# DeltaNet heads: k stays unscaled, its length goes into decay rows made in each head and into column factors; the sum of the two outputs on VectorE, its squares on ScalarE

**Profile.** How to read it: one execution, slowest core, us unless ns; L and a number is a source line. 1 busy time by engine, 2 the same in 40 slices (tenths; PEclk the granted TensorE clock), 3 DMA queues, 4 the chain that set the end, 5 groups by cost and what they waited for, 6 DMA issues and landing times.

```text
span 2531.7 us, 39569 instructions
## 1 busy us (share of the span) xinstructions
PE 2379.4 (94%) x14398; PEld 1735.9 (69%) x14398; DVE 1001.7 (40%) x2052; ACT 934.6 (37%) x2443; POOL 289.1 (11%) x196
## 2 busy tenths in 40 slices
PE   6979999999999999999999999829999999999994
PEld 3455656566666656565655554429999999999994
DVE  2447574756657575744424422750001000100012
ACT  3154555546364555555421113312232222223212
POOL 0012220302121221201100000000100110101000
PEclk9989999999999999999999999859999999999997
DMA  9511212120211212021343312267887888688864
GB/s 330 217 47 36 67 26 77 26 63 15 59 44 37 67 36 67 1 77 36 127 159 108 114 69 100 81 220 240 289 298 253 269 291 299 233 289 289 288 226 159
DMA packets 196567, 362.53 MB, mean 143 GB/s; under 512 B 8922, under 2 KB 70311, under 8 KB 193355
## 3 DMA queue, kind: packets, MB, share of 16 engines
q1 hardware_dynamic: 190027, 341.77, 38.8%
q0 software_dynamic: 6400, 18.88, 3.0%
HBM read 319.97 MB, written 40.65 MB: 142 GB/s over the span
## 4 chain that ended last, share of the span: by engine, by line
PE 91%; DVE 4%; DMA 2%; ACT 1%; issue 1%; SPq 0%; POOL 0%; DVEq 0%; ACTq 0%; POOLq 0%
PE bank L610 32%; PE bank L2051 20%; PE bank L2065 10%; PE bank L1486 5%; PE bank L1731 5%; PE bank L796 3%; PE bank L1504 2%; PE bank L788 2%; PE bank L865 1%; PE bank L854 1%; PE bank L870 1%; PE bank L781 1%; PE bank L845 1%; PE bank L869 1%; DMA arena<-in_ada_w 1%
## 5 line engine op out<-in xcount | busy, mean ns | idle before, releaser
L610 PE MATMUL bank<-arena 128*128 128x512 f32 (+1 forms) x2496 | 927.8, 497 | 18.8 <-DMA arena<-in_w_in 16.4
L2051 PE MATMUL bank<-arena 128*128 128x144 f32 x4096 | 513.0, 286 | 5.1 <-ACT arena L2084 5.1
L2051 PEld LDWEIGHTS bank<-arena 128*128 128x128 f32 x4096 | 509.7, 190 | 5.3 <-ACT arena L2084 5.3
L610 PEld LDWEIGHTS bank<-arena 128*128 128x128 f32 x2496 | 375.1, 192 | 174.7 <-issue 171.7
L2133 DVE TENSOR_TENSOR arena<-arena,bank 128x144 f32<-128x144 f32 x128 | 38.9, 304 | 706.8 <-ACT arena L2092 706.8
L2065 PE MATMUL bank<-arena 128*128 128x144 f32 x2048 | 257.2, 286 | 0.7 <-DVE arena L2133 0.7
L2065 PEld LDWEIGHTS bank<-arena 128*128 128x128 f32 x2048 | 253.8, 189 | 1.9 <-DVE arena L2133 0.9
L796 PEld LDWEIGHTS bank<-arena 128*128 128x128 f16 x1296 | 98.3, 98 | 169.3 <-issue 156.2
L970 ACT ACTIVATE arena<-bank 128x384 f16<-128x384 f16 (+1 forms) x360 | 160.1, 496 | 139.7 <-PE bank L796 101.5
L2092 ACT ACTIVATE arena<-bank 128x144 f32<-128x144 f32 x128 | 37.3, 291 | 464.4 <-PE bank L2051 464.4
L641 ACT ACTIVATE arena<-bank 128x512 f32<-128x512 f32 (+1 forms) x156 | 76.7, 492 | 251.3 <-PE bank L610 251.0
(11 more groups left out here) (274 smaller groups left out, 2666.0 us busy)
## 6 DMA issues: line engine op xcount, KB each, us to landing
arena<-in_exp_w_gate SPq DMA_DIRECT2D x32, 2048.0 KB, 10.2
arena<-in_exp_w_up SPq DMA_DIRECT2D x32, 2048.0 KB, 15.7
arena<-in_exp_w_down SPq DMA_DIRECT2D x32, 2048.0 KB, 10.9
arena<-in_w_in SPq DMA_DIRECT2D x52, 512.0 KB, 5.2
arena<-in_ada_w SPq DMA_DIRECT2D x24, 1024.0 KB, 7.4
side_dram<-arena SPq DMA_DIRECT2D x20, 576.0 KB, 3.2
arena<-side_dram SPq DMA_DIRECT2D x20, 576.0 KB, 3.9
arena<-g_dram SPq DMA_DIRECT2D x16, 576.0 KB, 4.8
```

Source lines behind the costliest of these rows:

```text
L610: ins = nc.tensor.matmul(unit_bank(order, name)[:, 0:n], w[:, k, :], hT3[:, k, at:at + n], start=(k == 0), stop=(k == KD - 1))
L2051: last = nc.tensor.matmul(banks[3 + f % 2][:, m * CAP:(m + 1) * CAP], w_unit[2 * half + m][:, k, col:col + P], xsT[:, k, :], start=(k == 0 ...
```

**Old kernel.**

- median of 3 runs: 2535.82 us (2535.07 to 2535.94)
- profiled execution: 2533.46 us, span 2531.7 us, granted TensorE clock 0.973
- busy over the span: PE 2379.4 us (94%), DVE 1001.7 (40%), ACT 934.6 (37%), POOL 289.1 (11%)
- PE busy in 450 to 600 us, inside the heads: 149.29 of 150.00 us, at clock 1.00
- other engines, same 150 us: DVE 90.97, ACT 81.44, POOL 32.07 us
- decay rows spread over the partitions (`arena<-g_dram`): 4.8 us from issue to landing
- one head's differences of decays, one direction (L1058, DVE): 1.85 us
- Exp of both directions' decay tiles (L952, ACT): 2.23 us

**Computes.**

```python
def l2norm(x):
    return x * lax.rsqrt(jnp.sum(x * x, axis=-1, keepdims=True) + EPS)
...
def gated_delta_chunked(q, k, v, beta, g, s0):
    ...
    g = jnp.cumsum(g, axis=-1)
    strict = jnp.tril(jnp.ones((CHUNK, CHUNK), bool), -1)
    incl = jnp.tril(jnp.ones((CHUNK, CHUNK), bool))
    decay = jnp.exp(jnp.where(incl, g[..., :, None] - g[..., None, :], -jnp.inf))
    k_beta = k * beta[..., None]
    lmat = jnp.where(strict, jnp.einsum('bhnck,bhnsk->bhncs', k_beta, k) * decay, 0.0)
    a = lmat + jnp.eye(CHUNK, dtype=jnp.float32)
    rhs = jnp.concatenate([v * beta[..., None], k_beta * jnp.exp(g)[..., None]], axis=-1)
    sol = lax.linalg.triangular_solve(a, rhs, left_side=True, lower=True, unit_diagonal=True)
    u, w = sol[..., :DV], sol[..., DV:]
    attn = jnp.einsum('bhnck,bhnsk->bhncs', q, k) * decay
    q_dec = q * jnp.exp(g)[..., None]
    k_dec = k * jnp.exp(g[..., -1:] - g)[..., None]
    d_last = jnp.exp(g[..., -1])
    ...
    def step(S, inp):
        u_c, w_c, q_c, k_c, attn_c, d_c = inp
        v_new = u_c - jnp.einsum('bhck,bhkv->bhcv', w_c, S)
        o_c = (jnp.einsum('bhck,bhkv->bhcv', q_c, S)
               + jnp.einsum('bhcs,bhsv->bhcv', attn_c, v_new))
        S = S * d_c[..., None, None] + jnp.einsum('bhck,bhcv->bhkv', k_c, v_new)
        return S, o_c
...
def deltanet_mixer(proj, conv_w, a_log, dt_bias, onorm_g, s0_f, s0_b):
    ...
    qkv = jax.nn.silu(short_conv(proj[..., OFF_Q:OFF_G], conv_w)).astype(jnp.float32)
    ...
    q = l2norm(q) * (DN_HEAD_DIM ** -0.5)
    k = l2norm(k)
    ...
    o_f, s_f = gated_delta_chunked(q, k, v, beta[:, :, 0], g[:, :, 0], s0_f)
    flip = lambda t: jnp.flip(t, axis=1)
    o_b, s_b = gated_delta_chunked(flip(q), flip(k), flip(v), flip(beta[:, :, 1]),
                                   flip(g[:, :, 1]), s0_b)
    o = o_f + flip(o_b)
    o = o * lax.rsqrt(jnp.mean(o * o, axis=-1, keepdims=True) + EPS)
    o = o * onorm_g.astype(jnp.float32) * jax.nn.silu(gate)
    return o.reshape(B, L, DN_DIM).astype(proj.dtype), s_f, s_b
```

**Modification.** The kernel before sums k's squares with a ones matmul, makes 1/length from it over a whole tile and multiplies k by it. The new one leaves k unscaled: it turns k into token rows first, squares these on ScalarE with an accumulated sum, takes the logarithm of the length, and puts it into the decay columns. TensorE turns these columns (three small transposes a head), the rows go out to DRAM and come back spread over the partitions, and the differences of decays are formed from them. The prologue no longer turns the decays of all heads. The remaining uses of k's length are factors of one column each. Unit `q2` moves ahead of `A0`, and the place `kk` takes 24 matmuls where it took 16. At the end of the head VectorE adds the two outputs and ScalarE squares and sums them; GpSimd did both products, and VectorE the sum.

```diff
-        USES = {0: ["qT", "kT", "kk"], 1: ["nk", "vT", "kq"]}
+        USES = {0: ["kT", "qT", "kk"], 1: ["gT", "vT", "kq"]}
...
-        ORDER = ("q1", "q0", "v0", "k0", "g0", "A0", "B0", "q2", "v1", "v2", "k1", "k2", "g1", "g2", "A1", "A2", "B1", "B2")
+        ORDER = ("q1", "q0", "v0", "k0", "g0", "q2", "A0", "B0", "v1", "v2", "k1", "k2", "g1", "g2", "A1", "A2", "B1", "B2")
...
-        FILLS = {"start": 6, "nk": 5, "qT": 16, "kk": 16, "Y20": 8, "Y21": 8, "Y22": 2, "X0": 1, "X1": 1, "X2": 1, "res": 2, "fix": 4, "end1": 6}
+        FILLS = {"start": 6, "kT": 5, "qT": 16, "kk": 24, "Y20": 8, "Y21": 8, "Y22": 2, "X0": 1, "X1": 1, "X2": 1, "res": 2, "fix": 4, "end1": 6}
...
-        def load_decay_and_state(sp, h, what="both"):
+        def load_decays(sp, h):
+
+            all_drained(sp, h, 1, "gT")
+            sp.dma_start(g_dram[bass.ds(h, 1), :].rearrange("o (g r c) -> (o r) g c", g=3, r=6), g_rows[0:6, :].rearrange("p (g c) -> p g c", g=3)).then_inc(sem("g_saved"), 16)
+            sp.wait_ge(sem("g_saved"), 16 * h + 16)
             for d in range(2):
-                if what != "state":
-                    sp.dma_start(grow[d], g_dram[bass.ds(h + d * H, 1), :].to_broadcast([P, T])).then_inc(sem(f"head_in{d}"), 16)
-                if what != "decay":
-                    sp.dma_start(S[d][1], (a["state_dn_fwd"], a["state_dn_bwd"])[d].rearrange("b l h k v -> (b l h k) v")[bass.ds(h * P, P), :]).then_inc(sem(f"head_in{d}"), 16)
+                sp.dma_start(grow[d], g_dram[bass.ds(h, 1), d * T:(d + 1) * T].to_broadcast([P, T])).then_inc(sem(f"head_in{d}"), 16)
+
+        def load_states(sp, h):
+            for d in range(2):
+                sp.dma_start(S[d][1], (a["state_dn_fwd"], a["state_dn_bwd"])[d].rearrange("b l h k v -> (b l h k) v")[bass.ds(h * P, P), :]).then_inc(sem(f"head_in{d}"), 16)
...
             def head(h):
+                load_decays(sp, h)
...
@@ -752,26 +748,27 @@
                 for _ in range(FILLS.get(place, UNITS_MAX * KD)):
                     next(side_work, None)
 
+            def turn_tokens(d, name, src):
+                for g in range(3):
+                    if name != "kT":
+                        drained(pe, h, d, name, g)
+                    for i in range(3):
+                        last = nc.tensor.transpose(TRI[d][g][:, i * P:(i + 1) * P], src[:, tcol(3 * g + i):tcol(3 * g + i) + P], ident)
+                    last.then_inc(sem(f"filled{d}"), 1)
+
             fill("start")
             pe.wait_ge(sem("scan_done"), h + 1)
-            pe.wait_ge(sem("sq_ready"), h + 1)
-            for b, (at, n) in enumerate(SPAN):
-                nc.tensor.matmul(TRI[1][b][:, 0:n], ones, k_square[:, at:at + n], start=True, stop=True).then_inc(sem("filled1"), 1)
-            fill("nk")
+            pe.wait_ge(sem("qk_silu"), 2 * h + 1)
+            turn_tokens(0, "kT", kT)
+            fill("kT")
             pe.wait_ge(sem("qk_silu"), 2 * h + 2)
+            turn_tokens(0, "qT", qT)
+            pe.wait_ge(sem("columns"), 5 * h + 2)
             for g in range(3):
-                for i in range(3):
-                    last = nc.tensor.transpose(TRI[0][g][:, i * P:(i + 1) * P], qT[:, tcol(3 * g + i):tcol(3 * g + i) + P], ident)
-                last.then_inc(sem("filled0"), 1)
+                nc.tensor.transpose(TRI[1][g][0:6, 0:P], g_cols[:, 6 * g:6 * g + 6], ident).then_inc(sem("filled1"), 1)
             fill("qT")
-
-            for d, name in ((0, "kT"), (1, "vT")):
-                pe.wait_ge(sem("k_normed" if d == 0 else "v_ready"), h + 1)
-                for g in range(3):
-                    drained(pe, h, d, name, g)
-                    for i in range(3):
-                        last = nc.tensor.transpose(TRI[d][g][:, i * P:(i + 1) * P], (kT, vT)[d][:, tcol(3 * g + i):tcol(3 * g + i) + P], ident)
-                    last.then_inc(sem(f"filled{d}"), 1)
+            pe.wait_ge(sem("v_ready"), h + 1)
+            turn_tokens(1, "vT", vT)
 
             for d, name in enumerate(("kk", "kq")):
                 for g in range(3):
@@ -911,10 +908,6 @@
                     last.then_inc(sem("v_ready"), 1)
                 else:
                     last.then_inc(sem("qk_silu"), 1)
-                if j == 1:
-                    act.wait_ge(sem("qk_silu"), 2 * h + 1)
-                    nc.scalar.activation(k_square[:, 0:CTX], kT[:, 0:CTX], ACT.Square)
-                    nc.scalar.activation(k_square[:, CTX:T], kT[:, LAT0:LAT0 + LAT], ACT.Square).then_inc(sem("sq_ready"), 1)
 
             silu(1)
             silu(0)
@@ -924,32 +917,33 @@
 
             act.wait_ge(sem("scan_done"), h + 1)
             evac("start")
-            for b, (at, n) in enumerate(SPAN):
-                filled(act, h, 1, "nk", b)
-                nc.scalar.activation(k_square[:, at:at + n], TRI[1][b][:, 0:n], ACT.Ln, bias=eps_c).then_inc(sem("drained1_act"), 1)
-            all_drained(act, h, 1, "nk")
-            nc.scalar.activation(k_square, k_square, ACT.Exp, scale=-0.5).then_inc(sem("rnorm"), 1)
-            evac("nk")
-
-            for g in range(3):
-                filled(act, h, 0, "qT", g)
-                for i in range(3):
-                    t = 3 * g + i
-                    last = nc.scalar.activation(kq_flat[0][:, t * P:(t + 1) * P], TRI[0][g][:, i * P:(i + 1) * P], ACT.Square, accum_out=q_norm[:, t:t + 1])
-                last.then_inc(sem("drained0_act"), 1)
-            all_drained(act, h, 0, "qT")
-            nc.scalar.activation(q_norm, q_norm, ACT.Ln, bias=eps_c).then_inc(sem("q_ln"), 1)
-            act.wait_ge(sem("q_ln"), h + 1)
-            nc.scalar.activation(q_norm, q_norm, ACT.Exp, scale=-0.5, bias=qscale_c)
+
+
+            def squares(name, junk, sums, kept=None):
+                for g in range(3):
+                    filled(act, h, 0, name, g)
+                    for i in range(3):
+                        t = 3 * g + i
+                        last = nc.scalar.activation(junk[:, t * P:(t + 1) * P], TRI[0][g][:, i * P:(i + 1) * P], ACT.Square, accum_out=sums[:, t:t + 1])
+                    if kept is not None:
+                        last = nc.scalar.activation(flat(kept, g), TRI[0][g][:, 0:384], ACT.Copy)
+                    last.then_inc(sem("drained0_act"), 1)
+                all_drained(act, h, 0, name)
+
+            squares("kT", dm_flat[1], k_rec, ktok)
+            nc.scalar.activation(k_log, k_rec, ACT.Ln, bias=eps_c).then_inc(sem("lengths"), 1)
+            act.wait_ge(sem("lengths"), 3 * h + 1)
+            nc.scalar.activation(k_rec, k_log, ACT.Exp, scale=-0.5).then_inc(sem("lengths"), 1)
+            evac("kT")
+            squares("qT", kq_flat[0], q_norm)
+            nc.scalar.activation(q_norm, q_norm, ACT.Ln, bias=eps_c).then_inc(sem("lengths"), 1)
             evac("qT")
-
-            for g in range(3):
-                filled(act, h, 0, "kT", g)
-                nc.scalar.activation(flat(ktok, g), TRI[0][g][:, 0:384], ACT.Copy).then_inc(sem("drained0_act"), 1)
 
             for d in range(2):
                 act.wait_ge(sem("gdiff"), 2 * h + d + 1)
                 nc.scalar.activation(dm_flat[d], dm_flat[d], ACT.Exp).then_inc(sem("decay_exp"), 1)
+            act.wait_ge(sem("columns"), 5 * h + 5)
+            nc.scalar.activation(q_norm, q_arg, ACT.Exp, scale=-0.5, bias=qscale_c)
             act.wait_ge(sem("b_out"), 16 * h + 16)
             for g in range(3):
                 filled(act, h, 1, "kq", g)
@@ -1000,7 +994,7 @@
                 for d in range(2):
                     ti = tile_at(d, t)
                     act.wait_ge(sem(f"vn_filled{d}"), h * NT + t + 1)
-                    nc.scalar.activation(scan[:, 2, d, :], TRI[d][1][:, 0:P], ACT.Copy, scale=tab["kd"][:, ti, bass.ds(h + d * H, 1)])
+                    nc.scalar.activation(scan[:, 2, d, :], TRI[d][1][:, 0:P], ACT.Copy, scale=kd_k[d][:, ti:ti + 1])
                     nc.scalar.activation(scan[:, 1, d, :], TRI[d][1][:, 0:P], ACT.Copy).then_inc(sem(f"vn_ready{d}"), 1)
 
...
@@ -1019,6 +1013,10 @@
                 outputs(t)
                 evac(f"scan{t}c")
             evac("end1")
+            act.wait_ge(sem("o_added"), h + 1)
+            for t in range(NT):
+                last = nc.scalar.activation(kq[1][:, t, :], kq[0][:, t, :], ACT.Square, accum_out=orow[:, t:t + 1])
+            last.then_inc(sem("o_sumsq"), 1)
             act.wait_ge(sem("o_sumsq"), h + 1)
             nc.scalar.activation(orow, orow, ACT.Ln, scale=1.0 / P, bias=eps_c).then_inc(sem("o_ln"), 1)
             act.wait_ge(sem("o_ln"), h + 1)
@@ -1051,25 +1049,41 @@
 
         def body_dve(dve, h, last_h=False):
             def decay_arguments(d):
+
                 dve.wait_ge(sem(f"head_in{d}"), 32 * h + 32)
-                if d == 1:
-                    dve.wait_ge(sem("k_normed"), h + 1)
                 for t in range(NT):
                     last = nc.vector.tensor_scalar(dm_flat[d][:, t * P:(t + 1) * P], grow[d][:, t * P:(t + 1) * P],
```

(75 more changed lines are left out.)

**After the run.** Run time went up by 3.1%.

| | before | after |
|---|---|---|
| median | 2535.82 us (2534.79 to 2536.63, 5 runs) | 2614.19 us (2609.99 to 2619.59, 5 runs) |
| ratio | | 1.0309, 95% interval 1.0297 to 1.0321 |
| span of the profiled execution | 2531.7 us | 2617.8 us |
| granted TensorE clock over the span | 0.973 | 0.956 |
| PE busy | 2379.4 us | 2401.1 us |

The change makes the kernel slower by 78 us, 3.1%, outside the range that was given (2558 to 2590 us). The profiled execution of the new kernel is the longest of its five, so spans differ by more than medians do (86.1 us for 78).

A forecast was written before the change was run, and what follows sets the result against it. TensorE was taken to bound the heads, busy 149.29 of 150 us. A loop head sums to +6.1 us, times seven +43; last head and prologue give -2: 2576 us, range 2558 to 2590.

The forecast's parts named there:

- Removed work: In the heads: ones matmul gone, 2.1 us a head, three new transposes add 0.4; net -1.7, prologue about -1 us.
- The wait at the end of the head: Seven matmuls left to cover the tail, output ready near 282.2: TensorE idles about 5.3 us in seven loop heads.
- The wait in front of q2: Front of a head: about 2 us, an estimate, as ScalarE copies out q2's bank only behind both decay exponentials.
- The wait for the columns: Front of a head: TensorE waits about 0.5 us for k's length columns, as ScalarE squares and copies k first.
- GpSimd's squares were not what TensorE waited for: Squares leaving GpSimd: claimed not to be what TensorE waited for, with no time given for them.
- The step that failed: Sum of a loop head: -1.7 + 5.3 + 0.5 + 2 = +6.1 us, waits entered at their length only.

The follow-up runs named there:

- the schedule alone: The kernel before with only ORDER and FILLS of the new one (q2 before A0, 24 matmuls at kk, nothing left at end2): 2600.30 us, ratio 1.025.

**Why the prediction had the direction and the waits right, and the time too low.**

The forecast was 2576 us, slower, in the range 2558 to 2590. Measured were 2614.19 us, 78 us above before; 40 us were forecast. What it lacks is above all the lower clock behind the waits (28.8 us) and a new wait at the turn of the loop (9.2 us).

**The main cause.** TensorE, busy in 149.3 of 150 us of the heads before, now waits, 66 us more in all, and its matmuls behind the waits run slower, 29 us more. The change starts the decay tiles of a head only when k's length is known and in the decay rows, and that makes them late by nearly 6 us a head: in the second head the second exponential of the decay tiles ended 18.1 us after the head's first projection in the kernel before and 24.0 us after it in the new one. With order and fills put back and the unit k0 copied out early, TensorE waited 40.7 us in seven heads for the first tiles masked with them. The way through DRAM may be one part of this lateness, VectorE's copies, which now come ahead of the differences of decays, another; no run separates the two. The change moves eight matmuls forward to cover this. These come from the end of the head, where they covered the normalisation of the output, and there TensorE now waits 37.0 us, besides 18.4 us in front of unit q2, whose bank ScalarE copies out only behind the late tiles. Each wait also costs clock. With order and fills alone in the old kernel the time was already 2600.3 us; with them put back in the new one it was 2589.0 us. Neither part is free.

**Step by step.**

- *Removed work, forecast -1.7 us a head and -1 us in the prologue.* Nearly so. The ones matmul was 16.8 us; the transposes of q, k, v and decay columns rose from 26.2 to 33.0 us. With 1.1 us in the prologue that is -11 us of busy time, where -15 were forecast.
- *The wait at the end of the head, forecast 5.3 us in seven heads.* Right, to the tenth: 37.0 us, 7 times, 5.3 at most. Counting the matmuls that `FILLS` leaves for `end2` (none, where it left eight of 144) and following ScalarE's own order gave it. The tenth is luck: the nine squares took 2.76 us for the 2.46 assumed, and they began 0.5 us behind the last matmul and not 0.7.
- *The wait in front of q2, forecast 2 us.* Measured 2.6 us, 18.4 in all. The subtraction of the decays took 4.63 us for both directions, where 2 x 1.85 were assumed: in the second head its last record took 1.30 us, the others 0.28, and GpSimd ran a selection beside it (317.15 to 318.40 us). Whether the one slows the other wasn't tested. The step had the subtraction wait for the store and the load; in the trace VectorE goes to it straight from its own copies and waits for the rows only once, 0.2 us.
- *The wait for the columns, forecast 0.5 us.* Measured 0.2 us.
- *GpSimd's squares were not what TensorE waited for.* Right for the kernel before: with only the sum and the squares of the outputs moved it took 2543.0 us, 0.26% more, and TensorE didn't wait for the output. Without the eight matmuls they count: the wait is 3.9 us a head with order and fills alone changed, and 5.3 us in the new kernel.
- *The step that failed: that a wait costs its length and no more.* The sum held no term for the clock and none for the turn of the loop. The projections took 949.4 us for 927.8 and the output transposes 16.4 us for 9.2: 28.8 us for the same work, and none of it in the prologue, where the projections took 56.6 us (155 records) for 57.4 (156). At the end of the first head the granted clock was 0.50, from 291 until about 297 us, with the wait from 288.4 to 293.7. Waits called issue at the turn of the loop were another 9.2 us, 3.1 to 3.3 us in three heads.

By the traces the account is: waits 37.0 + 18.4 + 1.7 + 9.2 = 66.3 us, and busy time +21.7 us, which is -11.1 of work, +28.8 at the lower clock in projections and output transposes, and +4.0 elsewhere, in the prologue above all. That is 88 us, where the spans of the profiled executions differ by 86.1.

**The clock.** The lower level is 1.2 GHz, the full one 2.4. It came after every wait at the end of a head, and it went when the idle time was taken away: with the wait filled by six useless matmuls the same nine transposes took 1.20 us at clock 1.00 instead of 2.18. With k0 copied out early, a wait of 18.4 us taken away saved 26 us. The Trainium skill, in "TensorE: Matmul & The Clock Gate", section "What's actually happening", says that a gate sets the clock by how busy TensorE has been lately, and has two states, 1.2 and 2.4 GHz. The traces here agree, with 0.50 and 1.00 in whole windows.

**The turn of the loop.** The wait for the normalised output is the last one ahead of the loop's branch. At the first turn, from the product's end to the first projection of the next head went 4.1 us in the kernel before (without a wait), 3.8 us with the sum and squares alone moved (1.2 us of it idle), 4.3 us with the schedule alone (2.0 us idle) and 3.8 us with the wait filled (2.6 us idle). So the kernel before had just enough work behind that wait, and whatever makes the output later shows. In the new kernel it is 2.0 us where the turn doesn't wait (293.66 to 295.69 us) and 5.3 to 5.6 us in the three turns that have a wait of 3.1 to 3.3 us (444.36 to 449.68 in the first of them). DMA queue q8, of the kind "instruction", moves packets of about 16 KB (90 of them are 1.47 MB). In the new kernel it moves two in each turn that waits and nine until the next turn, but none from a turn inside the loop that doesn't wait until the next one. In the other kernels named here it moves one at each turn inside the loop, and some 3 us after the packet of the first turn the first projection starts. In all eight kernels that were traced, the 30 waits at turns of over 1 us each have such a packet close ahead of them, and no turn without a packet waits. The Trainium skill, in "Runtime: NRT & Kernel Launch", section "Instruction fetch mechanics", says that a taken branch to code that the engine doesn't hold at that moment makes it fetch the code first. The traces agree with it as far as they go. So what the turn waits for is, by all that the traces show, code of the loop that is fetched again. That is a match of times and no test: the profile doesn't name the queue's engine, no run changed the fetching alone, and why the new kernel fetches at every second turn only stays open.

**What to carry to other kernels.**

On an engine that is busy all the time, filling work is a fixed stock: what is moved to cover one chain is taken from another, so count what is left at every place, the last one above all, and lay the chain there beside it in the order of the engine that runs it. When a change makes TensorE idle for some us where it never was, add the cost of the lower clock behind each wait to the wait itself, from the durations of the same matmuls at the two levels: here seven heads lost 55 us in two waits and some 29 us more behind them. At the turn of a loop, look at the packets of the instruction queues as well: with a packet there, the work queued behind the last wait has to cover about 4 us here. And two waits that come from one late input don't add: removing the first made the second grow by as much.

**What the runs showed of the hardware that was not expected.**

- Matmuls slow down behind a wait of 2.6 to 5.3 us: nine f32 transposes of 128x128 took 2.18 us at granted clock 0.50 and 1.15 to 1.20 us at 1.00. Behind a wait of 1.2 us they didn't: with only the sum and the squares moved, the clock stayed at 1.00 and the six projection matmuls took 5.41 us, as before.
- Keeping TensorE busy with useless matmuls kept the clock, yet gained nothing (2622.6 us against 2614.2), as the turn of the loop then waited 2.5 to 3.2 us in six heads, where it had waited in three, and the clock fell behind that. The six matmuls also brought back packets of instruction queue q8 at every turn.
- Between the last released wait of a loop body and the first projection of the next turn lay 3.8 to 4.3 us at the first turn of four kernels, busy or idle, with one packet of instruction queue q8 in it. In the new kernel it was 2.0 us without a packet and 5.3 to 5.6 us with two.
- A loop's code isn't always fetched again: in the new kernel queue q8 moved nine packets each over the third, fifth and seventh head and none over the second, fourth and sixth.
- A square with an accumulated sum over 128x128 on ScalarE shows as 0.30 us and 0.19 us of reading the accumulator, but nine of them from SBUF take only 291.73 - 288.97 = 2.76 us: the records overlap.
